# Triangular systems of a gated delta rule: 32-row diagonal blocks on VectorE, off-diagonal blocks on TensorE, inverses kept in SBUF

**Profile.** One profiled execution on the slowest core, in us unless ns is written; L12 is line 12 of the kernel. 1 busy time (PEld: TensorE's weight loads), 2 busy tenths in 40 slices (PEclk: granted clock), 3 DMA queues, 4 the chain that ended last, 5 costly groups with the idle time before them and its releaser, 6 DMA issues. The chain is left out here.

```text
span 819.4 us, 12430 instructions; the slowest of 8 cores (808.4 to 819.4 us)
## 1 busy us (share of the span) xinstructions
PE 677.3 (83%) x4927; PEld 567.2 (69%) x4927; DVE 463.3 (57%) x679; ACT 248.5 (30%) x450; POOL 220.7 (27%) x205
## 2 busy tenths in 40 slices
PE   0618898988899947799976599987799997999994
PEld 0316688966666735588865588876357996999994
DVE  3799667337544799997994133332546255444201
ACT  5144332463443133233210122253434012332101
POOL 0020223233223398659994100000523000000000
PEclk9958998789899979899997799999669997999998
DMA  8992763122825933355644599793800669987600
GB/s 252 292 328 98 235 227 107 48 69 82 229 69 142 291 121 102 113 170 171 171 161 140 174 308 297 206 334 152 308 0 2 251 213 325 345 289 265 197 2 26
DMA packets 81420, 149.79 MB, mean 183 GB/s; under 512 B 27665, under 2 KB 47313, under 8 KB 81106
## 3 DMA queue, kind: packets, MB, share of 16 engines
q1 hardware_dynamic: 81362, 149.00, 57.3%
HBM read 125.84 MB, written 23.13 MB: 182 GB/s over the span
## 5 line engine op out<-in xcount | busy, mean ns | idle before, releaser
L1022 PE MATMUL prep_ps_s<-h_hi,h_w_hi 128*128 128x512 f32 x256 | 110.2, 431 | 37.7 <-ACT prep_stage L740 26.3
L1022 PE MATMUL prep_ps_s<-h_lo,h_w_hi 128*128 128x512 f32 x256 | 104.9, 410 | 0.0
L1022 PE MATMUL prep_ps_s<-h_hi,h_w_lo 128*128 128x512 f32 x256 | 104.6, 409 | 0.0
L1022 PEld LDWEIGHTS prep_ps_s<-h_hi,h_w_hi 128*128 128x128 f32 x256 | 50.8, 198 | 56.5 <-issue 17.6
L1006 DVE TENSOR_TENSOR early<-prep_r,h_x_k 128x324 f32<-128x324 f32 (+51 forms) x59 | 60.9, 1032 | 6.3 <-POOL prep_r L843 4.5
L1008 DVE TENSOR_TENSOR prep_r<-prep_r,early 128x324 f32<-128x324 f32 (+51 forms) x59 | 61.5, 1042 | 2.0
L1874 PE MATMUL tail_ps_b<-tail_h,weights_ring 128*128 128x130 f32 x544 | 62.3, 277 | 0.0
L1874 PEld LDWEIGHTS tail_ps_b<-tail_h,weights_ring 128*128 128x128 f32 x544 | 62.2, 193 | 0.0
L1022 PEld LDWEIGHTS prep_ps_s<-h_hi,h_w_lo 128*128 128x128 f32 x256 | 50.3, 197 | 12.3
L251 POOL TENSOR_TENSOR h_w_lo<-h_raw,h_w_hi 128x1024 fp32r<-128x1024 f32 x10 | 24.1, 2412 | 126.8 <-ACT h_w_hi L185 126.8
L1022 PEld LDWEIGHTS prep_ps_s<-h_lo,h_w_hi 128*128 128x128 f32 x256 | 50.6, 198 | 10.4
(11 more groups left out here) (252 smaller groups left out, 1237.8 us busy)
## 6 DMA issues: line engine op xcount, KB each, us to landing
weights_ring<-w_tail_dram SPq DMA_DIRECT2D x79, 512.0 KB, 8.9
table<-w_ada_dram SPq DMA_DIRECT2D x48, 512.0 KB, 12.1
early<-w_tail_dram SPq DMA_DIRECT2D x29, 512.0 KB, 9.7
h_raw<-w_in_dram SPq DMA_DIRECT2D x25, 514.0 KB, 4.4
proj_dram<-prep_stage SPq DMA_DIRECT2D x32, 256.0 KB, 2.6
tables_dram<-table SPq DMA_DIRECT2D x32, 256.0 KB, 4.3
table<-tables_dram SPq DMA_DIRECT2D x16, 512.0 KB, 6.9
table<-proj_dram SPq DMA_DIRECT2D x12, 512.0 KB, 5.3
```

The costliest lines, as they stand in the source:

```text
L1022: mm = pe.matmul(ps[half][:], w, h, start=q == 0 and i == 0, stop=q == KD - 1 and i == 2)
```

**Timings so far.**

- time, median of 3 runs: 838.24 us (821.5 to 842.14)
- the profiled execution: 820.7 us, span 819.4 us on its slowest core
- busy in the span: PE 677.3 us (83%), DVE 463.3 us (57%), ACT 248.5 us (30%), POOL 220.7 us (27%)
- VectorE on the substitution (two lines, 59 instructions each): 60.9 + 61.5 us
- GpSimd on the substitution (two lines, 63 each): 48.7 + 49.9 us
- TensorE on the projection in `prepare` (768 matmuls): 110.2 + 104.9 + 104.6 us

**Reference program.**

```python
kb = kc * bc
L = jnp.where(strict, jnp.einsum("bhnid,bhnjd->bhnij", kb, kc) * decay, 0.0)
eye = jnp.eye(C, dtype=f32)                       # C = 64
T = lax.linalg.triangular_solve(eye + L, jnp.broadcast_to(eye, L.shape),
                                left_side=True, lower=True, unit_diagonal=True)
u = jnp.einsum("bhnij,bhnjd->bhnid", T, vc * bc)
w = jnp.einsum("bhnij,bhnjd->bhnid", T, kb * jnp.exp(gcum)[..., None])
# then a scan over the 16 chunks: v_new = u - w @ state, o, state update
```

**Change tried.** The inverse of a unit lower triangular matrix with blocks A (upper left), B (lower left) and D (lower right) is A', -D'BA', D', with A' and D' the inverses of A and D. Now VectorE inverts A and D of all systems together, in 31 steps over both, of at most 2x16x16 elements; GpSimd scales B and takes no part in the substitution. The 31 steps are spread over 76 ticks of the projection in place of all but 22. Four 32x32-block transposes on VectorE turn A', D' and B so that rows lie on partitions. TensorE then forms B A' and D' (B A') in four passes of 64 small matmuls (32x32 by 32x32, float32), each on one of four quadrants of the array, with VectorE and ScalarE emptying PSUM between them. The inverses are put together in an SBUF buffer that later holds the keys of `stick`; `recur` reads them there, the DRAM tensor for the inverses is gone, and the load of those keys waits for the last chunk's products. `project_a` keeps two of its buffers in the same place.

```diff
@@ -433,14 +433,16 @@
...
-SHARE, LATE = 4, 36
-KEPT_TICKS = 22
-VALUE_GAP = 5
-SOLVE_WAIT = 16
+BLOCK = CHUNK // 2
+SOLVE_TICKS = 76
+VALUE_FIRST, VALUE_GAP = 1, 3
+SOLVE_WAIT = 14
 T_SLOTS = 8
-TABLES_FROM = CHUNK - 1 - 2 * T_SLOTS
@@ -500,25 +502,30 @@
...
 
-    work = [200 + min(j + 1, LATE) * (CHUNK - 1 - j) for j in range(CHUNK - 1)]
-    rest = FULL * 2 * KD - KEPT_TICKS - emitted[0]
-    for j in range(CHUNK - 1):
+    h, after = 0, VALUE_FIRST
+    work = [250 + 2 * (j + 1) * (BLOCK - 1 - j) for j in range(BLOCK - 1)]
+    for j in range(BLOCK - 1):
         side("solve", j)
-        dense(emitted_at(work, j + 1, rest) - emitted_at(work, j, rest))
-        h, gap = divmod(j - 2, VALUE_GAP)
-        if 0 <= h < HEADS and gap == 0:
-            assert emitted[0] >= 2 * KD * min(h + 3, HEADS) + 8
+        dense(emitted_at(work, j + 1, SOLVE_TICKS) - emitted_at(work, j, SOLVE_TICKS))
+        if h < HEADS and j >= after and emitted[0] >= 2 * KD * min(h + 3, HEADS) + 8:
             side("value", h)
             if h + 2 < HEADS:
                 side("load_v", h + 2)
             if h:
                 side("ship", "value", h - 1)
-        if j == 2 + VALUE_GAP * HEADS:
-            side("ship", "value", HEADS - 1)
-        n, gap = divmod(j - TABLES_FROM, 2)
-        if 0 <= n < T_SLOTS and gap == 0:
-            side("tables", n)
+            h, after = h + 1, j + VALUE_GAP
+    assert h == HEADS
+    side("ship", "value", HEADS - 1)
+    side("turn")
+    dense(2)
+    for e in range(2):
+        side("cross", e)
+        dense(3)
+        side("corner", e)
+        dense(3)
+    for n in range(T_SLOTS):
+        side("tables", n)
+        dense(2)
     side("solved")
     dense(1 << 20)
@@ -564,11 +571,20 @@
...
     lt = g.x_k[:].rearrange("p b n -> p (b n)").rearrange("p (j i) -> p j i", j=CHUNK)
-    r = ph.sb("r", [P, CHUNK, CHUNK])
-    part, part_pool = g.early[:, 0], g.early[:, 2]
...
+    cross = g.early[:, 2].rearrange("p (a b) -> p a b", a=BLOCK)
+    made = g.early[:, 0].rearrange("p (s c) -> p s c", s=BLOCK)
+    cross_t, first, first_t, second_t = (g.x_k[:, i].rearrange("p (s x) -> p s x", s=BLOCK) for i in range(4))
+    inv = g.sbk[:].rearrange("p b n -> p (b n)").rearrange("p (s i) -> p s i", i=CHUNK)
+    quadrants = [slice(q * BLOCK, (q + 1) * BLOCK) for q in range(4)]
+    part = g.early[:, 0]
 
...
     ps_a, ps_b, ps_c = (side_ps[:, i] for i in range(3))
+    ps_four = side_ps[:, 0:2].rearrange("p a (k n) -> p (a k) n", k=2)
@@ -699,15 +718,24 @@
...
+                    sp.wait_ge(solve_step, SOLVED)
                 load_table(sp, g, d, n)
+            elif kind == "cross" and index[0] == 0:
...
+                sp.wait_ge(solve_step, TURNED)
+                for r_half in range(2):
+                    even, odd = quadrants[2 * r_half], quadrants[2 * r_half + 1]
+                    sp.dma_start(inv[even, BLOCK:2 * BLOCK, 0:BLOCK], first_t[odd]).then_inc(st_s, 16)
+                    sp.dma_start(inv[odd, 0:BLOCK, BLOCK:CHUNK], second_t[even]).then_inc(st_s, 16)
             elif kind == "solved":
-                sp.wait_ge(solve_step, SOLVE_STEPS)
-                sp.wait_ge(pool_step, POOL_STEPS)
-                sp.dma_start(d["solved"], r[:]).then_inc(st_s, 16)
+                sp.wait_ge(cross_taken, 8)
+                sp.wait_ge(corner_done, 2)
                 for c in range(3, EARLY_W):
                     load_chunk(sp, g, d, c)
@@ -806,6 +834,26 @@
...
                 act.sem_inc(ring_full, 1)
+            elif kind == "cross":
+                e, = index
+                for q in (2, 3):
+                    act.wait_ge(cross_done, e + 1)
+                    src = ps_four[quadrants[q], q]
+                    act.activation(made[quadrants[q], 16 * e:16 * (e + 1)].rearrange("p s c -> p (s c)"), src, ACT.Copy)\
+                       .then_inc(cross_taken, 1)
+            elif kind == "corner":
+                e, = index
+                act.wait_ge(corner_done, e + 1)
+                for q in (2, 3):
+                    rows, at = quadrants[q // 2 * 2], q % 2 * BLOCK + 16 * e
+                    act.activation(inv[rows, at:at + 16, BLOCK:CHUNK], ps_four[rows, q].rearrange("p (s i) -> p s i", s=16),
+                                   ACT.Copy, scale=-1.0).then_inc(corner_taken, 1)
+                if e == 1:
+                    for r_half in range(2):
+                        even, odd = quadrants[2 * r_half], quadrants[2 * r_half + 1]
+                        act.wait_ge(solve_step, TURNED)
+                        act.activation(inv[even, 0:BLOCK, 0:BLOCK], first_t[even], ACT.Copy).then_inc(placed, 1)
+                        act.activation(inv[odd, BLOCK:2 * BLOCK, BLOCK:CHUNK], second_t[odd], ACT.Copy).then_inc(placed, 1)
@@ -831,16 +879,6 @@
...
-        def solve(j):
-            cols = slice(0, min(j + 1, SHARE)) if j < LATE else slice(LATE, j + 1)
-            c, i = cols.stop - cols.start, CHUNK - 1 - j
-            out = part_pool[:, 0:c * i].rearrange("p (c i) -> p c i", c=c)
-            pool.wait_ge(pool_step, 2 + 2 * j)
-            pool.tensor_tensor(out, r[:, cols, j:j + 1].to_broadcast([P, c, i]),
-                               lt[:, j:j + 1, j + 1:CHUNK].to_broadcast([P, c, i]), ALU.mult).then_inc(pool_step, 1)
-            pool.wait_ge(pool_step, 2 + 2 * j + 1)
-            pool.tensor_tensor(r[:, cols, j + 1:CHUNK], r[:, cols, j + 1:CHUNK], out, ALU.subtract).then_inc(pool_step, 1)
@@ -856,19 +894,18 @@
...
-                pool.wait_ge(r_zeroed, 1)
+                for r_half in range(2):
+                    pool.wait_ge(r_zeroed, r_half + 1)
+                    pool.memset(inv[quadrants[2 * r_half + 1], :, 0:BLOCK], 0.0).then_inc(r_zeroed, 1)
+                pool.wait_ge(r_zeroed, 3)
             elif kind == "solve_scale":
-                late, n = slice(EARLY_J, CHUNK), CHUNK - EARLY_J
                 pool.wait_ge(ld_s, 16)
                 pool.wait_ge(solve_step, 1)
-                pool.tensor_tensor(lt[:, late], lt[:, late], by_sys[:].unsqueeze(1).to_broadcast([P, n, CHUNK]), ALU.mult)\
-                    .then_inc(pool_step, 1)
-                pool.wait_ge(pool_step, 1)
-                pool.tensor_tensor(lt[:, late], lt[:, late], rn_sys[:, late].unsqueeze(2).to_broadcast([P, n, CHUNK]), ALU.mult)\
-                    .then_inc(pool_step, 1)
-                pool.wait_ge(solve_step, 4)
-            elif kind == "solve":
-                solve(*index)
+                by_row = by_sys[:, BLOCK:CHUNK].unsqueeze(1).to_broadcast([P, BLOCK, BLOCK])
+                pool.tensor_tensor(cross, lt[:, 0:BLOCK, BLOCK:CHUNK], by_row, ALU.mult).then_inc(cross_scaled, 1)
+                by_col = rn_sys[:, 0:BLOCK].unsqueeze(2).to_broadcast([P, BLOCK, BLOCK])
+                pool.wait_ge(cross_scaled, 1)
+                pool.tensor_tensor(cross, cross, by_col, ALU.mult).then_inc(cross_scaled, 1)
 
     @block.vector
@@ -984,28 +1021,46 @@
...
-                then(dve.memset(r[:].rearrange("p c i -> p (c i)")[:, 0:CHUNK * CHUNK:CHUNK + 1], 1.0), solve_step)
+                for half in range(2):
+                    unit = r[:, half].rearrange("p c i -> p (c i)")[:, 0:BLOCK * BLOCK:BLOCK + 1]
+                    then(dve.memset(unit, 1.0), solve_step)
             elif kind == "solve_scale":
-                early = slice(0, EARLY_J)
                 dve.wait_ge(ld_s, 16)
-                then(dve.tensor_tensor(lt[:, early], lt[:, early], by_sys[:].unsqueeze(1).to_broadcast([P, EARLY_J, CHUNK]), ALU.mult),
-                     solve_step)
-                then(dve.tensor_tensor(lt[:, early], lt[:, early], rn_sys[:, early].unsqueeze(2).to_broadcast([P, EARLY_J, CHUNK]), ALU.mult),
-                     solve_step)
+                dve.wait_ge(st_q, 16)
+                for half in range(2):
+                    at = slice(half * BLOCK, (half + 1) * BLOCK)
+                    by_row = by_sys[:, at].unsqueeze(1).to_broadcast([P, BLOCK, BLOCK])
+                    then(dve.tensor_tensor(diag[:, half], lt[:, at, at], by_row, ALU.mult), solve_step)
+                by_col = rn_sys[:].rearrange("p (g j) -> p g j", g=2).unsqueeze(3).to_broadcast([P, 2, BLOCK, BLOCK])
+                then(dve.tensor_tensor(diag, diag, by_col, ALU.mult), solve_step)
             elif kind == "solve":
                 j, = index
-                if j == EARLY_J:
-                    dve.wait_ge(pool_step, 2)
-                if j == LATE:
-                    dve.wait_ge(pool_step, 2 + 2 * j)
-                cols = slice(SHARE if j < LATE else 0, min(j + 1, LATE))
-                if j < SHARE:
-                    continue
-                c, i = cols.stop - cols.start, CHUNK - 1 - j
-                out = part[:, 0:c * i].rearrange("p (c i) -> p c i", c=c)
-                then(dve.tensor_tensor(out, r[:, cols, j:j + 1].to_broadcast([P, c, i]),
-                                       lt[:, j:j + 1, j + 1:CHUNK].to_broadcast([P, c, i]), ALU.mult), solve_step)
```

(102 more changed lines are left out.)

**Effect.** The kernel now needs 2.8% less time.

The changed kernel takes 800.81 us (median of 4 runs, 799.99 to 819.13). The kernel before, run again beside it, has a median of 832.69 us (4 runs, 821.5 to 842.14). The ratio of the changed kernel to it is 0.972, 95% interval 0.965 to 0.979, so the changed kernel is 2.8% faster. (In some runs one die has a lower clock; the ratios of this document leave those out, the medians don't.) The profiled execution took 801.16 us, with a span of 799.9 us on its slowest core.

The account below looks back on a forecast made before the run. TensorE's projection, held up by VectorE and GpSimd, was taken to bound the stage. About 30 - 13 - 4 - 1 + 3 = 15 us of gain, up to 20 us if the clock stays up, gave 820 us, range 801 to 834 us.

Parts of the forecast that it names:

- the mechanism: In `prepare`, TensorE's projection sets the stage length and VectorE and GpSimd hold it up; some 31 us lost.
- 30 us of relief: Projection stage: most of the 31 us lost to waits and low clock returns, a gain of 30 us before costs.
- 18 us of costs: Projection stage: 13 us for small matmuls, 4 us for turns and PSUM round trips, 1 us for low-clock remnants.
- 3 us for the inverses' way through DRAM: First chunk of the recurrence: dropping the inverses' DRAM round trip gives back 2.72 us, entered as 3 us.
- VectorE's substitution: Under the projection: falls from 122 us to an estimated 35 us, with 21,800 elements a partition in 62 instructions.
- scaling 4,096 elements in place of 5,632: VectorE, ahead of its first convolution: fewer elements scaled shorten TensorE's wait of 10.38 us by about 4 us.
- 13 us for the 256 small products: TensorE, among the projection: 256 small matmuls at 43 ns each cost 11 to 15 us, entered as 13 us.
- 4 us for turning the blocks and for the round trips through PSUM: Between the small matmuls, in order with the projection: turns and PSUM round trips cost another 4 us.
- 1 us for the low clock: Projection on TensorE: low-clock remnants cost 1 us.
- The way to a slower end: Quadrant matmuls not overlapping, 100 ns or more each: 26 us plus 10 us waits, about 845 us; slower by over 2%: 0.09.
- The keys' load: Before the stick stage: load waits for the last chunk, some 10 us later than 540.33 us, and should stay hidden.

**Why the prediction was right in direction and about right in size, and where its sum was off.**

The forecast was 820 us in a range of 801 to 834 us, 18 us or 2.2% below the 838.24 us of the kernel before. The kernel came out at 800.81 us, at the very edge of the range (0.2 us under it), 2.8% faster (interval 2.1 to 3.5%). The direction was right, and so was the mechanism, that TensorE's projection in `prepare` is held up by VectorE and GpSimd and gains from their relief. That these two also slow each other was not in the forecast. Its sum for the gain was 30 us of relief, less 18 us of costs, plus 3 us for the inverses' way through DRAM, 15 us. Two terms were too large and one was missing; that the two were too large by nearly the same amount, 8 and 7 us, is luck.

**Main cause.** The projection on TensorE stood behind VectorE and GpSimd, and these two slowed each other. With a load of GpSimd's old size put back into the changed kernel (as many elements in half the steps, so rather an upper bound for its share), the gain vanished: ratio 0.999 to the kernel before, projection 288.6 us in place of 267.3 us. VectorE's substitution, unchanged in that kernel, was busy for 58.6 us in place of 36.8 us on core 0, so slower instructions on VectorE are enough to account for the 21 us, and TensorE had no wait for GpSimd's own work there. In the kernel before, cutting only VectorE's share to one column a step shortened the projection from 279.6 to 255.8 us, and cutting only GpSimd's to 260.5 us. Neither engine can be called the one holder: each sped up when the other was relieved. GpSimd's two operations of the substitution were busy for 98.5 us before and 60.8 us with VectorE relieved (median of its multiply 772 and 476 ns), VectorE's for 122.4 us before and 106.2 us with GpSimd relieved. The Trainium skill, "SBUF — State Buffer", section "Who interferes with whom", states that a VectorE instruction with two SBUF inputs contends with a GpSimd instruction that reads SBUF. The substitution on both engines is of that kind, and the durations agree. How the gain of the change itself divides into fewer elements on VectorE and faster instructions was not separated.

**The relief, forecast at 30 us, was 22 us.** The forecast read off the trace that the stage lost 31 us to waits and to the low clock, and took most of it to come back. The changed kernel's projection is 11.5 us shorter, and its small products cost 10.9 us (with 60 of 64 left out of each pass it took 256.4 us in place of 267.3 us), so 22 us came back. VectorE's substitution, forecast to fall from 122 to 35 us, fell to 36.8 us. What stayed are the waits of TensorE for PSUM that VectorE's convolutions empty, 14.2 us on the slowest core, where they had been 24.1 us on the slowest core before. The largest of them, 10.38 us around the start of the substitution, became 9.73 us, where 4 us less had been forecast from scaling 4,096 elements in place of 5,632. The step took the saving from the element count. The scaling took 8.8 us of VectorE before (3.09 and 5.68 us) and 8.5 us now: the first 1,024 elements took 1.23 us, the next 1,024, beside GpSimd's own scaling, 3.29 us.

```profile
280.70 4.55 DVE L1033 TENSOR_TENSOR table<-h_x_k,prep_by_sys 128x1024 f32<-128x1024 f32 x2 [3.21 <-DMA h_x_k<-systems_dram]
280.74 3.43 POOL L905 TENSOR_TENSOR early<-h_x_k,prep_by_sys 128x1024 f32<-128x1024 f32 x1 [4.06 <-DMA h_x_k<-systems_dram]
...
285.29 3.88 DVE L1035 TENSOR_TENSOR table<-table,prep_rn_sys 128x2048 f32<-128x2048 f32 x1
...
291.95 2.31 DVE L938 SCALAR_TENSOR_TENSOR prep_stage<-prep_ps_s,prep_taps,prep_stage 128x511 f32<-128x511 f32 x3
```

```profile
L1033 DVE TENSOR_TENSOR table<-h_x_k,prep_by_sys x2: 1225/2260/3295, 280.7 to 282.0; 128x1024 f32<-128x1024 f32 x2
```

Four substitution steps still stand between the scaling and the convolution that TensorE waits for.

**The costs, forecast at 18 us, were about 11 us.** The forecast had 13 us for the 256 small products, 4 us for turning the blocks and for the round trips through PSUM, and 1 us for the low clock. The price of a small product was read off a line that says x16 for 0.68 us, taken as sixteen products of 43 ns. It was eight: a float32 product is two records, so the 64x64 ones cost 85 ns each, and at that price 256 would have cost 22 us. But the 32x32 products on four quadrants cost 22 ns each (64 in 1.42 us), in line with the Trainium skill, "TensorE: Matmul & The Clock Gate", section "The mechanism", by which tiles at different positions of the array overlap. The two errors had opposite signs: too many products counted in the line, and 32x32 products taken to cost as much as 64x64 ones. At 22 ns the 256 products need 5.7 us. On the slowest core pauses inside two of the passes add 1.85 and 2.53 us, which the profile lays to no engine. The clock adds to that: it was 0.83 at 360 to 380 us, and for some 13 of the projection's products there the next start came 0.43 us later in place of 0.23 us, an estimated 2.6 us. With the products left out, the clock was 1.00 in that stretch. These make 12.7 us on that core, where the median difference of the eight cores is 10.9 us. The forecast of 4 us for turns and round trips was too much, because the ticks put between the passes covered them: TensorE waited 0.78 us for the turned blocks, which the 22 us of relief already bear, and not at all for the round trips. The way to a slower end that the forecast named, products that do not overlap at 100 ns or more, did not occur; its figures (36 us in place of the 17 us for products, turns and round trips) give about 842 us, not the 845 us written there.

**The term that was missing: 6.7 us at the end of the stage.** From the last tick of the projection to the recurrence's first product it was 10.9 us before and is 4.2 us now. Before, the substitution ended 4 us ahead of the projection's end, and its 2 MB store and two weight chunks went into the DMA queue ahead of the projection's last stores; ScalarE's last evacuations came only after one of those, at 444.88 us on a core whose last tick began at 437.4 us. The trace of the kernel before showed this pause in full (10.7 us of waiting on one core, 8.73 us on the slowest), and the forecast counted only the wait of 2.72 us for the first inverses. It is the early finish that removed it: with the trip through DRAM put back into the changed kernel, store issued 20 us ahead of the end, the pause was still 4.1 us.

**The DRAM trip, forecast at 3 us, was worth about 2 us.** With it put back, the first product with an inverse came 7.1 us after the recurrence's first product, as against 5.4 us in one execution of the changed kernel and 4.6 us in another.

**The keys' load stayed hidden, as forecast.** Since the keys' buffer now holds the inverses, their load waits for the last chunk. It was issued at 530.46 us; the stick stage's first products at 552.98 us waited 3.09 us for VectorE's copies, as before, and not for the keys.

Put together: 22.4 - 10.9 + 6.7 + 1.6 is 19.8 us, where the forecast had 30 - 18 + 3 = 15 us. A further 3.8 us by the medians lie behind the first chunk. No run isolates them, and two executions of the changed kernel differ there by 15 us (351.9 and 366.7 us), so they may be no effect of the change.

**What to carry to other kernels.**

Where VectorE and GpSimd share elementwise work with two SBUF inputs, price each one's operations with the other idle before calling the split a gain: here a load of the helper's old size, put back into the changed kernel, made VectorE's substitution busy for 58.6 us in place of 36.8 us and took the whole gain of 2.8% away. When side work hangs on a dense stage, look at where it ends relative to the stage: here a 2 MB store issued 4 us ahead of the end stood in front of the stage's own last stores, and the pause to the next stage was 10.9 us in place of 4.2 us. And see whether the record count of a group is the number of operations before a price is divided by it.

**What the runs showed of the hardware that was not expected.**

- VectorE's operations on two SBUF tensors depend on what GpSimd does at that moment. With GpSimd's load in the changed kernel, two operations of nearly one size on VectorE took 1.14 us and 0.68 us. The first lies beside five multiplies on GpSimd, the second begins as they end:

```profile
328.43 5.13 POOL L915 TENSOR_TENSOR prep_idle<-prep_idle 128x329 f32<-128x329 f32 x5
...
330.11 1.14 DVE L1050 TENSOR_TENSOR prep_r<-prep_r,early 128x512 f32<-128x512 f32 x1
...
333.51 0.68 DVE L1048 TENSOR_TENSOR early<-prep_r,table 128x510 f32<-128x510 f32 x1
```

- Small products pause within a pass although nothing that the profile shows holds them: 1.85 us after 86 records of one pass and 2.53 us after 77 of another, on the changed kernel's slowest core, and up to 3.4 us in a second execution of it. What ends such a pause was not tried.
